# Up projections of a decoder trunk with the tokens as stationary operand

## The chip, the core and the metric

One core of a Trainium2 chip runs the whole program. The metric is the device time of one execution in microseconds (us), the median of several runs. The engines are TensorE (PE, with its weight loads PEld), VectorE (DVE), ScalarE (ACT), GpSimd (POOL) and SyncE (SP); each works through its own queue in order and waits for the others by semaphores.

## The reference

Two layers on 256 tokens of 2048 channels, all in float32. Each has a mixer (layer 0 attention, layer 1 pooling) and then the gated MLP that the change touches, with 5632 hidden features:

```
def conv_ffn(h, w_up, conv_w, conv_b, w_down):
    u = h @ w_up                                  # 2048 -> 2 * 5632
    up = jnp.pad(u, ((0, 0), (CONV_WIDTH - 1, 0), (0, 0)))
    y = conv_b
    for i in range(CONV_WIDTH):                   # 3 taps over the tokens
        y = y + up[:, i:i + S] * conv_w[i]
    a, g = jnp.split(y, 2, axis=-1)
    return (jax.nn.silu(g) * a) @ w_down
```

Ahead of each half of a layer stands an RMS norm with shift and scale from `c @ w_mod[l] + b_mod[l]`, 12288 values per layer; the result of each half is gated by such values too.

## The kernel before

**Number format.** Each float32 operand of a large product is split into a high and a low part (`x_hi` in the fp32r format, `x_lo` the rest), and a product is three matmuls: high by high, high by low, low by high. Weights come in units of 512 rows by 512 columns (1 MB) into four `raw` slots. `split` makes a unit's parts in two halves of 256 rows: ACT copies `raw` to `w_hi`, DVE subtracts for `w_lo`. `w_hi` and `w_lo` have four slots of half a unit, so the split of a half waits until PE has used the half that lies four halves back (`slots_used`, `sub_used`). At step j (while PE is at unit j) ACT and DVE split unit j + 2; the second half of that split waits for the end of unit j.

**Stages of an MLP.** The 11 tiles of 512 hidden features are worked off in blocks of 4, 4 and 3 (`BLOCKS`). A block is first its up projections: for each tile a *pair* of groups (half 0 is `a`, half 1 is `g`), each of four units over the 2048 input channels, so eight steps j = 0 to 7 per pair (`up_pair`). Then its down projections: 16 units (12 in the last block), as one unit per step.

**Up unit before (`unit`, `sub`).** Weight tiles of 128x128 are stationary, 256 tokens move: 48 matmuls of 256 columns. The result has features on partitions and tokens along the free axis, in PSUM banks 2 x half and 2 x half + 1. That is what the convolution over tokens needs: ACT does the last tap with the bias (`conv_last_tap`, four instructions of 128x256), DVE adds the other two taps (`conv_taps`, eight instructions), straight from PSUM.

**Down unit (`unit_tok`).** Tokens are stationary (128 at a time), 512 weight columns move: 24 matmuls of 512 columns; the result has tokens on partitions.

**End of a pair.** At step 7, behind `split` of unit 9 (the next stage's unit 1), follow on ACT and DVE in turn: the taps of `g`, Silu (ACT), the product of both halves (DVE), `g_hi` (ACT) and `g_lo` (DVE). PE doesn't wait there: it goes on with the next pair or with the down units, which wait for `glo_ready` of as many pairs as they need.

**What runs beside it.** In layer 0's MLP, DVE also works off the modulation products of 24 chunks of 512 columns. A chunk has eight pieces (piece 0 on ACT as `first_products`, pieces 1 to 7 on DVE as two multiply-adds each, piece 7 with one addition more), loaded by POOL; PE sums it by `mod_sum`, DVE adds the bias by `mod_bias`. A plan in Python places the pieces: `STEPS` is the free time that it reckons for DVE at each step (in an up pair 3.31 us, less 3.1 at step 3 and less 6.1 at step 7, for the taps and for the end of the pair), and `MLP_AT` gives each step pieces as the free time adds up. At a step the pieces stand on DVE ahead of the split. In layer 1 four chunks stand in the first block, two pieces at each of steps 1, 2, 5 and 6 and the bias at the end of the pair. In the first down stage of each layer PE makes gate rows (`gate_rows`) ahead of the third unit.

Of the kernel before, what the change touches and what calls it, by code (L numbers as in the profile page):

```python
# [34 lines left out]
def decoder_trunk(nc, x, c, w_mod, b_mod, norm_gain, w_attn_in, b_forget, w_attn_out, w_pool,  # L35
# [36 lines left out]
    with ExitStack() as ctx:  # L72
# [65 lines left out]
        junk = work[:, 2048:3072].rearrange("p (a n) -> p a n", a=QT)  # L138
        gated = work[:, 3072:4096].rearrange("p (a n) -> p a n", a=QT)
# [27 lines left out]
        def bank_tile(g2, t):  # L167
            return ps[:, 2 * g2 + t // 2, (t % 2) * 256:(t % 2) * 256 + 256]

# [69 lines left out]
        o_lo = sem("o_lo")  # L239
        conv_act = sem("conv_act")  # L240
# [331 lines left out]
        def _(pe):  # L572
# [25 lines left out]
            def unit_tok(q, j, k0, first, last, act_hi, act_lo, g2, h_need=None):  # L598

                for h in range(2):  # L600
                    if h_need is not None:
# [261 lines left out]
            def mlp(l):  # L863
# [9 lines left out]
                for g0, n in BLOCKS:  # L873
                    last_block = n == 3

                    def up_pair(i):
                        first = isinstance(i, int) and i == g0 == 0
                        for half in range(2):
                            group_slot_free(g + 2 * i + half)
                            if first and half:  # L880
                                pe.wait_ge(t_ready, KT * nm + KT)
                            for ks in range(4):
                                if l == 0:
                                    chunk_sum(q + 2 * i + half, ks)
                                unit(q + 2 * i + half, ks, 4 * ks, ks == 0, ks == 3, h_hi, h_lo, half,
                                     h_need=KT * nm)
                                if first and half == 0 and ks < 2:
                                    transposes(nm, ks + 2)
                        if l == 1 and g0 == 0:
                            mod_sum(i + ch, 0, NH)  # L890

                    if l == 0:
                        for i in range(n):
                            up_pair(i)
                    else:
                        if g0 == 0:
                            up_pair(0)
                        with pe.Fori(int(g0 == 0), n) as i:
                            up_pair(i)
                    q += 2 * n  # L900
                    g += 2 * n
                    if not last_block:
                        for i in range(2):
                            for half in range(2):
                                group_slot_free(g + 2 * i + half)
                                for ks in range(4):
                                    if g0 == 0 and i == half == 0 and ks == 2:
                                        pe.wait_ge(mod_ready, 24 * (l + 1))
                                        gate_rows(2 * l + 1, lambda k: mods[:, 96 * l + G2 + k:96 * l + G2 + k + 1])
                                    chunk_sum(q + 2 * i + half, ks)  # L910
                                    pe.wait_ge(glo_ready, 2 * (gi + g0 + ks + 1))
                                    unit_tok(q + 2 * i + half, ks, 4 * ks, ks == 0, ks == 3, g_hi, g_lo, half)
                        q += 4
                        g += 4
                    else:
                        for cg in range(4):
                            group_slot_free(g + cg)
                            for ks in range(3):
# [3 lines left out]
                                unit_tok(q + u // 4, u % 4, 4 * ks, ks == 0, ks == 2, g_hi, g_lo, cg % 2)  # L922
# [48 lines left out]
        def _(act):  # L971
# [228 lines left out]
            def conv_last_tap(l, used, dst, first_tile, slot, need):  # L1200

                act.wait_ge(sub_used, used)
                act.wait_ge(gg_ready, need)
                for t in range(4):
                    A(dst[:, t, :], bank_tile(slot, t), ACT.Identity,
# [3 lines left out]
            def mlp(l):  # L1209
# [8 lines left out]
                for g0, n in BLOCKS:  # L1218

                    def up_pair(i):  # L1220
                        for half in range(2):
                            for ks in range(4):
# [8 lines left out]
                                if not (first and j < 2):  # L1231
                                    split(q + 2 * i, j + 2)
                                if ks == 3:
                                    conv_last_tap(l, 8 * q + 16 * i + 8 * (half + 1), (ya, yg)[half],
                                                  4 * i + (4 * g0 + FT * half), half,
                                                  2 * i + (2 * (gi + g0) + 1))

                        for b in range(2):
                            act.wait_ge((bank0_free, bank1_free)[b], g + 2 * i + 2)
                            A(yg[:, 2 * b:2 * b + 2, :], yg[:, 2 * b:2 * b + 2, :], ACT.Silu).then_inc(silu_done, 1)  # L1240
                        for b in range(2):
                            act.wait_ge(gg_ready, 2 * i + (2 * (gi + g0) + b + 2))
                            A(g_hi[:, ds(4 * i + 2 * b, 2), :], yg[:, 2 * b:2 * b + 2, :],
                              ACT.Copy).then_inc(ghi_ready, 1)
# [4 lines left out]
                    else:  # L1249
                        if g0 == 0:  # L1250
                            up_pair(0)
                        with act.Fori(int(g0 == 0), n) as i:
                            up_pair(i)
                    q += 2 * n
                    g += 2 * n
                    if n == 4:
                        for i in range(2):
                            for j in range(8):
                                chunk_first(q + 2 * i, j)
                                split(q + 2 * i, j + 2)  # L1260
                                if g0 == i == 0 and j == 1:
# [4 lines left out]
                    else:  # L1266
                        sqrt_table()
                        for u in range(12):
                            chunk_first(q, u)
                            if u < 11 and 4 * q + u + 2 < UNITS:  # L1270
                                split(q + (u + 2) // 4, (u + 2) % 4)
                            if u in (2, 5, 8):
# [16 lines left out]
        def _(dve):  # L1289
# [278 lines left out]
            def conv_taps(l, dst, first_tile, slot, c0):  # L1568

                for b in range(2):  # L1570
                    dve.wait_ge(conv_act, c0 + 2 * b + 2)
                    for tap, sh in ((1, 1), (0, 2)):
                        for t in (2 * b, 2 * b + 1):
                            if tap == 0:
                                dve.wait_ge(conv_tap, c0 + t + 1)
                            i = V.scalar_tensor_tensor(  # L1576
                                dst[:, t, sh:SEQ], bank_tile(slot, t)[:, 0:SEQ - sh],
# [4 lines left out]
                    i.then_inc((bank0_free, bank1_free)[b], 1)  # L1582

            def mlp(l):
# [13 lines left out]
                for g0, n in BLOCKS:  # L1598
                    last_block = n == 3

                    def up_pair(i):
                        for half in range(2):
                            for ks in range(4):
# [17 lines left out]
                        for b in range(2):  # L1621
                            dve.wait_ge(silu_done, 2 * i + (2 * (gi + g0) + b + 1))
                            dve.wait_ge((bank0_free, bank1_free)[b], g + 2 * i + 1)
                            V.tensor_tensor(yg[:, 2 * b:2 * b + 2, :], yg[:, 2 * b:2 * b + 2, :],
                                            ya[:, 2 * b:2 * b + 2, :], ALU.mult).then_inc(gg_ready, 1)
                        for b in range(2):
                            dve.wait_ge(ghi_ready, 2 * i + (2 * (gi + g0) + b + 1))
                            V.tensor_tensor(g_lo[:, ds(4 * i + 2 * b, 2), :], yg[:, 2 * b:2 * b + 2, :],
                                            g_hi[:, ds(4 * i + 2 * b, 2), :].bitcast(F32),
                                            ALU.subtract).then_inc(glo_ready, 1)  # L1630
                        if l == 1 and g0 == 0:
                            mod_bias(i + ch, 1, i + (ch - 24))
# [4 lines left out]
                    else:  # L1637
                        if g0 == 0:
                            up_pair(0)
                        with dve.Fori(int(g0 == 0), n) as i:  # L1640
# [3 lines left out]
                    if g0 == 0:  # L1644
                        dve.wait_ge(mod_ready, 24 * (l + 1))
                    if not last_block:
                        for i in range(2):
                            for j in range(8):
                                chunk_pieces(q + 2 * i, j)
                                split(q + 2 * i, j + 2)  # L1650
                                chunk_bias(q + 2 * i, j)
# [6 lines left out]
                    else:  # L1658
                        for u in range(12):
# [6 lines left out]
                            if u < 11 and 4 * q + u + 2 < UNITS:  # L1666
                                split(q + (u + 2) // 4, (u + 2) % 4)
                            chunk_bias(q, u)
# [91 lines left out]
```

## Time and profile before

| what | value |
| --- | --- |
| median of 3 runs | 2129.35 us (2126.14 to 2129.95) |
| the profiled execution | 2128.03 us |
| its span on the core | 2126.4 us |
| PE busy | 2045.7 us (96%) |
| DVE busy | 1630.7 us (77%) |
| ACT busy | 1013.8 us (48%) |
| mean DMA rate | 262 GB/s |
| layer 0 MLP, about | 525 to 1302 us of the span |
| layer 1 MLP, about | 1356 to 2114 us of the span |

A matmul's time in the profile runs from its start to its modelled end, and the next one starts before that. The rate is therefore read from the distance of starts. Where a line says x8, eight instructions in a row are merged into it. What stands in brackets at its end is the idle time of the engine ahead of it and what ended it.

### The profile page before, as it was taken

What the parts mean: (1) busy time and instruction counts of PE and PEld (TensorE: products, weight loads), DVE (VectorE), ACT (ScalarE), POOL (GpSimd) and SP (SyncE); (2) the same over time, 40 slices, a digit from 0 to 9 for tenths busy, and PEclk for the clock granted to TensorE, in tenths of its full rate; (3) what the DMA queues carried; (4) which work ended last, traced back from release to release, by engine and by line L of the source; (5) the groups of instructions that cost most, each with busy time, mean ns of one, the idle gap of its engine ahead of it and who ended that gap; (6) DMA issues with size and microseconds to landing.
All of it is one profiled execution on the core that took longest, in us unless ns stands there. A gap on an engine that the chain in (4) does not pass through costs nothing.

```text
span 2126.4 us, 37206 instructions
## 1 busy us (share of the span) xinstructions
PE 2045.7 (96%) x13842; PEld 1892.9 (89%) x13842; DVE 1630.7 (77%) x2279; ACT 1013.8 (48%) x1353; POOL 305.3 (14%) x459
## 2 busy tenths in 40 slices
PE   3999989999999999999999999899999999999998
PEld 2778879887999989999899987799988999889997
DVE  5677778987899889898988986888855556555565
ACT  3322755554555544555445455554543445434453
POOL 3233342210022122111221210011000000000000
PEclk8999999999999999999999999999999999999999
DMA  9989889886789899898998884387755555555552
GB/s 331 328 324 333 291 284 327 312 296 214 248 303 328 316 321 339 317 337 303 325 349 314 309 300 144 102 303 261 260 171 190 183 188 181 186 191 177 196 180 99
DMA packets 235548, 556.09 MB, mean 262 GB/s; under 512 B 13992, under 2 KB 15000, under 8 KB 235160
## 3 DMA queue, kind: packets, MB, share of 16 engines
q1 hardware_dynamic: 180120, 352.93, 48.5%
q0 software_dynamic: 55296, 201.35, 26.4%
q8 instruction: 89, 1.46, 0.3%
q14 instruction: 43, 0.35, 0.0%
HBM read 552.14 MB, written 2.10 MB: 261 GB/s over the span
## 4 chain that ended last, share of the span: by engine, by line
PE 84%; DVE 5%; DMA 4%; issue 3%; ACT 3%; POOL 1%; DVEq 0%; ACTq 0%; POOLq 0%; SPq 0%
PE ps L587 16%; PE ps L589 16%; PE ps L588 16%; PE ps L613 10%; PE ps L615 10%; PE ps L614 10%; DMA mraw<-in_w_mod 3%; PE ps L633 2%; PE ps L651 2%; DVE macc L1322 2%; DVE w_lo L1308 1%; PE ps L630 1%; ACT w_hi L973 1%; DMA raw<-in_w_attn_in 1%; ACT work L973 1%
## 5 line engine op out<-in xcount | busy, mean ns | idle before, releaser
L973 ACT ACTIVATE w_hi<-raw 128x1024 fp32r<-128x1024 f32 x640 | 666.9, 1056 | 800.1 <-PE ps L589 486.6
L1308 DVE TENSOR_TENSOR w_lo<-raw,w_hi 128x1024 fp32r<-128x1024 f32 x640 | 765.5, 1222 | 367.6 <-ACT w_hi L973 366.1
L587 PE MATMUL ps<-h_hi,w_hi 128*128 128x256 f32 x3200 | 910.7, 285 | 2.6 <-DVE w_lo L1308 2.1
L588 PE MATMUL ps<-h_lo,w_hi 128*128 128x256 f32 x3200 | 906.1, 283 | 0.0
L589 PE MATMUL ps<-h_hi,w_lo 128*128 128x256 f32 x3200 | 906.0, 283 | 0.0
L587 PEld LDWEIGHTS ps<-h_hi,w_hi 128*128 128x128 f32 x3200 | 614.9, 192 | 4.5 <-issue 3.8
L588 PEld LDWEIGHTS ps<-h_lo,w_hi 128*128 128x128 f32 x3200 | 615.1, 192 | 0.4 <-issue 0.2
L589 PEld LDWEIGHTS ps<-h_hi,w_lo 128*128 128x128 f32 x3200 | 614.8, 192 | 0.0
L1322 DVE SCALAR_TENSOR_TENSOR macc<-mraw,cond,macc 128x512 f32<-128x512 f32 x636 | 439.7, 747 | 52.8 <-DMA mraw<-in_w_mod 34.0
L495 POOL DMA_DIRECT2D mraw<-in_w_mod x366 | 265.7, 726 | 1207.6 <-DVE macc L1322 915.3
L613 PE MATMUL ps<-w_hi,g_hi 128*128 128x512 f32 x832 | 326.0, 392 | 1.7 <-DVE w_lo L1308 1.7
L615 PE MATMUL ps<-w_hi,g_lo 128*128 128x512 f32 x832 | 324.0, 389 | 0.0
L614 PE MATMUL ps<-w_lo,g_hi 128*128 128x512 f32 x832 | 323.8, 389 | 0.0
L613 PEld LDWEIGHTS ps<-w_hi,g_hi 128*128 128x128 f32 x832 | 156.3, 188 | 34.1 <-issue 2.5
L615 PEld LDWEIGHTS ps<-w_hi,g_lo 128*128 128x128 f32 x832 | 156.2, 188 | 33.0
L614 PEld LDWEIGHTS ps<-w_lo,g_hi 128*128 128x128 f32 x832 | 156.3, 188 | 31.6
L1576 DVE SCALAR_TENSOR_TENSOR work<-ps,prm,work 128x255 f32<-128x255 f32 (+1 forms) x352 | 141.1, 474 | 0.0
L973 ACT ACTIVATE macc<-mraw,cond 128x512 f32<-128x512 f32 x96 | 63.8, 713 | 83.9 <-DMA mraw<-in_w_mod 83.8
L973 ACT ACTIVATE work<-ps,prm 128x256 f32<-128x256 f32 x176 | 84.4, 559 | 0.0
L651 PEld LDWEIGHTS ps<-ones,macc 128*128 128x128 f32 x384 | 49.3, 197 | 26.2 <-DVE macc L1326 17.8
L973 ACT ACTIVATE work<-work 128x512 f32<-128x512 f32 (+1 forms) x68 | 40.4, 594 | 64.4 <-DVE work L1576 46.9
L651 PE MATMUL ps<-ones,macc 128*128 128x1 f32 x384 | 47.9, 246 | 22.6 <-DVE macc L1326 16.1
(159 smaller groups left out, 1166.8 us busy)
## 6 DMA issues: line engine op xcount, KB each, us to landing
mraw<-in_w_mod POOLq DMA_DIRECT2D x366, 512.0 KB, 6.2
raw<-in_w_up SPq DMA_DIRECT2D x176, 1024.0 KB, 5.4
raw<-in_w_down SPq DMA_DIRECT2D x88, 1024.0 KB, 5.4
raw<-in_w_attn_in SPq DMA_DIRECT2D x48, 1024.0 KB, 8.2
raw<-in_w_attn_out SPq DMA_DIRECT2D x16, 1024.0 KB, 7.3
work<-in_w_mod POOLq DMA_DIRECT2D x12, 512.0 KB, 8.7
raw<-in_w_pool SPq DMA_DIRECT2D x4, 1024.0 KB, 5.2
pmat<-in_w_mod POOLq DMA_DIRECT2D x6, 512.0 KB, 10.7
```

Source lines behind the costliest of these rows:

```text
L495: pool.dma_start(slot, w_mod[l, 256 * j:256 * j + 256, ds(512 * c_l, 512)] .rearrange("(k p) n -> p k n", p=P)).then_inc(landed, 16)
L587: mm(o, wh, ah, start=st, stop=False, skip_group_check=True)
L588: mm(o, wh, al, start=False, stop=False, skip_group_check=True)
L589: i = mm(o, wl, ah, start=False, stop=last_half and kk == 1, skip_group_check=True)
L613: mm(o, ah, w_hi[:, s, kk, :], start=st, stop=False)
L614: mm(o, ah, w_lo[:, s, kk, :], start=False, stop=False)
L615: i = mm(o, al, w_hi[:, s, kk, :], start=False, stop=sp_)
L651: i = mm(ps[:, 7, 256 + t:257 + t], macc[:, a, 0, t * P:(t + 1) * P], ones[:, 0:1], start=True, stop=True)
L973: return nc.scalar.activation(o, i, f, **kw)
L1308: V.tensor_tensor(w_lo[:, s, :, :], raw[:, j % 4, h * 1024:(h + 1) * 1024].rearrange("p (k n) -> p k n", k=2), w_hi[:, s, :, :].bitcast(F3 ...
L1322: V.scalar_tensor_tensor(macc[:, a, kk, :], mod_slot(c_all, j)[:, kk, :], cond[:, k:k + 1], macc[:, a, kk, :], ALU.mult, ALU.add).then_inc ...
L1576: i = V.scalar_tensor_tensor(dst[:, t, sh:SEQ], bank_tile(slot, t)[:, 0:SEQ - sh], prm[:, ds(first_tile + CWcol(l, tap) + t, 1)], dst[:, t ...
```

## The change

The up units use `unit_tok` as the down units do. Their result has tokens on partitions. ACT copies each group from its two banks to `tk` in SBUF (`token_copy`, two instructions of 128x512, at steps 3 and 7), which frees the banks. PE turns `tk` with eight 128x128 transposes into banks 4 and 5 (`turn`, `turned_tile`); they stand between the two halves of the first unit of the next group. The convolution reads those banks instead: `conv_of(i, 0)` at step 4, and `finish(i)` (the taps of half 1 and the end of the pair) at step 0 of the next pair or of the down stage, on ACT and DVE behind the split of that step. `turn` waits for the copies and for the taps of the group before; the gate rows of the first down stage now also wait for the taps. `STEPS` and `MLP_AT` stay as they are. In layer 1 the first pair of each block is written out instead of looped.

```diff
+            def turn(g, n):
+
+                pe.wait_ge(bank0_free, g + 1)
+                pe.wait_ge(bank1_free, g + 1)
+                for b in range(2):
+                    if not (isinstance(n, int) and n == 0):
+                        pe.wait_ge((conv0_free, conv1_free)[b], n)
+                    for t in (2 * b, 2 * b + 1):
+                        for a in range(QT):
+                            i = nc.tensor.transpose(turned_tile(t)[:, a * P:(a + 1) * P],
+                                                    tk[:, a, t * P:(t + 1) * P], ident[:, :])
+                    i.then_inc(turned, 1)
...
-                                unit(q + 2 * i + half, ks, 4 * ks, ks == 0, ks == 3, h_hi, h_lo, half,
-                                     h_need=KT * nm)
+                                before = None if ks or start and half == 0 else \
+                                    (g + 2 * i + (half - 1), 2 * i + (2 * (gi + g0) + half - 1))
+                                unit_tok(q + 2 * i + half, ks, 4 * ks, ks == 0, ks == 3, h_hi, h_lo, half,
+                                         h_need=KT * nm, between=before)
...
                                     if g0 == 0 and i == half == 0 and ks == 2:
+                                        pe.wait_ge(conv0_free, 2 * (gi + n))
+                                        pe.wait_ge(conv1_free, 2 * (gi + n))
                                         pe.wait_ge(mod_ready, 24 * (l + 1))
...
+            def token_copy(used, slot, n):
 
                 act.wait_ge(sub_used, used)
+                if not (isinstance(n, int) and n == 0):
+                    act.wait_ge(turned, 2 * n)
+                for a in range(QT):
+                    A(tk[:, a, :], ps[:, 2 * slot + a, :], ACT.Copy).then_inc((bank0_free, bank1_free)[a], 1)
...
                                     split(q + 2 * i, j + 2)
                                 if l == 0:
                                     chunk_bias(q + 2 * i, j)
-                                if ks == 3:
-                                    conv_taps(l, (ya, yg)[half], 4 * i + (4 * g0 + FT * half), half,
-                                              8 * i + (8 * (gi + g0) + 4 * half))
...
+                                if j == 0 and not start:
+                                    finish(i - 1)
+                                if j == 4:
+                                    conv_of(i, 0)
```

## Rows read from the trace of the kernel before

**Rows 1.** The page: busy time by engine, and the chain that ended last.
```profile
PE 2045.7 (96%) x13842; PEld 1892.9 (89%) x13842; DVE 1630.7 (77%) x2279; ACT 1013.8 (48%) x1353; POOL 305.3 (14%) x459
PE 84%; DVE 5%; DMA 4%; issue 3%; ACT 3%; POOL 1%; DVEq 0%; ACTq 0%; POOLq 0%; SPq 0%
```

**Rows 2.** Table by stretch: us, busy PE, PEld, DVE, ACT, POOL, clock, DMA.
```profile
811.00:1002.00 191.00, 190.62 (x1593) 190.50 (x1592) 169.49 (x239) 96.61 (x120) 38.03 (x53) 1.00 0.89 319
...
1638.00:1822.00 184.00, 184.00 (x1534) 183.96 (x1533) 109.59 (x137) 87.11 (x104) 0.00 (x0) 1.00 0.56 182
```

**Rows 3.** PE's waits from 520 to 1310: total, times, longest.
```profile
PE ps L587 <- DVE w_lo L1308: 1.1, 2, 0.9
PE ps L613 <- DVE w_lo L1308: 1.0, 2, 0.6
```

**Rows 4.** Timeline of PE: first matmuls of layer 1's second block and stages behind.
```profile
1638.17 0.28 PE L587 MATMUL ps<-h_hi,w_hi 128*128 128x256 f32 x1
...
1822.48 0.40 PE L613 MATMUL ps<-w_hi,g_hi 128*128 128x512 f32 x1
...
1909.55 0.28 PE L587 MATMUL ps<-h_hi,w_hi 128*128 128x256 f32 x1
```

**Rows 5.** Timeline of PE: eight transposes within a stream of matmuls.
```profile
538.33 1.03 PE L682 MATMUL ps<-ident,work 128*128 128x128 f32 x8
539.12 0.37 PE L587 MATMUL ps<-h_hi,w_hi 128*128 128x256 f32 x1
539.32 0.28 PE L588 MATMUL ps<-h_lo,w_hi 128*128 128x256 f32 x1
```

**Rows 6.** Timeline of PE: a column sum within a stream of 512 columns.
```profile
1034.80 0.95 PE L651 MATMUL ps<-ones,macc 128*128 128x1 f32 x8
...
1035.93 0.40 PE L614 MATMUL ps<-w_lo,g_hi 128*128 128x512 f32 x1
```

**Rows 7.** Timeline of PE: the first matmul behind a pair of layer 0.
```profile
622.69 0.28 PE L587 MATMUL ps<-h_hi,w_hi 128*128 128x256 f32 x1
```

**Rows 8.** Timeline of ACT at the same end of a pair.
```profile
622.89 1.06 ACT L973 ACTIVATE w_hi<-raw 128x1024 fp32r<-128x1024 f32 x1 [1.76 <-PE ps L589]
623.85 1.92 ACT L973 ACTIVATE work<-ps,prm 128x256 f32<-128x256 f32 x4
```

**Rows 9.** Timeline of ACT: a copy of 128x512 out of PSUM, and the next.
```profile
1304.21 0.60 ACT L973 ACTIVATE work<-ps 128x512 f32<-128x512 f32 x1 [0.29 <-PE ps L661]
1304.70 0.62 ACT L973 ACTIVATE work<-x_tok 128x512 f32<-128x512 f32 x1
```

**Rows 10.** Timeline of DVE at the end of a pair of rows 7.
```profile
625.19 3.21 DVE L1576 SCALAR_TENSOR_TENSOR work<-ps,prm,work 128x255 f32<-128x255 f32 x8
...
629.70 1.48 DVE L1628 TENSOR_TENSOR g_lo<-work,g_hi 128x512 fp32r<-128x512 f32 x2
631.44 2.36 DVE L1308 TENSOR_TENSOR w_lo<-raw,w_hi 128x1024 fp32r<-128x1024 f32 x2 [0.26 <-ACT w_hi L973]
```

**Rows 11.** Timeline of DVE: a last piece's addition, and three pieces in a row.
```profile
587.23 0.69 DVE L1326 TENSOR_TENSOR macc<-macc 128x512 f32<-128x512 f32 x1
...
983.26 4.06 DVE L1322 SCALAR_TENSOR_TENSOR macc<-mraw,cond,macc 128x512 f32<-128x512 f32 x6
```

**Rows 12.** Timeline of PE: behind the last pair of layer 1's first block.
```profile
1546.61 0.95 PE L651 MATMUL ps<-ones,macc 128*128 128x1 f32 x8
```

**Rows 13.** Timeline of DVE: the bias at the end of that pair.
```profile
1555.29 0.15 DVE L1332 TENSOR_TENSOR mods<-ps,prm 128x4 f32 x1
```

**Rows 14.** Table by stretch behind PE's longest wait, columns as in rows 2.
```profile
522.00:524.00 2.00, 2.00 (x11) 2.00 (x11) 1.02 (x3) 0.73 (x3) 0.00 (x0) 0.50 0.00 0
```

**Rows 15.** Timeline of PE: sixteen transposes behind a long and a short wait.
```profile
521.76 3.65 PE L682 MATMUL ps<-ident,work 128*128 128x128 f32 x16 [5.08 <-ACT work L973]
...
1307.87 2.05 PE L682 MATMUL ps<-ident,work 128*128 128x128 f32 x16 [1.91 <-DVE work L1361]
```

More of the change, by code:

```diff
@@ L596, in unit, with unit_tok @@
                     sub(q, j, h, k0 + 2 * h, last and h == 1, first and h == 0, act_hi, act_lo, g2)
-            def unit_tok(q, j, k0, first, last, act_hi, act_lo, g2, h_need=None):
+            def unit_tok(q, j, k0, first, last, act_hi, act_lo, g2, h_need=None, between=None):
                 for h in range(2):
+                    if h and between is not None:
+                        turn(*between)
                     if h_need is not None:
@@ L876, in up_pair @@
                     def up_pair(i):
-                        first = isinstance(i, int) and i == g0 == 0
+                        start = isinstance(i, int) and i == 0
+                        first = start and g0 == 0
                         for half in range(2):
@@ L911, in mlp @@
                                     pe.wait_ge(glo_ready, 2 * (gi + g0 + ks + 1))
-                                    unit_tok(q + 2 * i + half, ks, 4 * ks, ks == 0, ks == 3, g_hi, g_lo, half)
+                                    before = (g - 1, 2 * (gi + g0 + n) - 1) if i == half == ks == 0 else None
+                                    unit_tok(q + 2 * i + half, ks, 4 * ks, ks == 0, ks == 3, g_hi, g_lo, half,
+                                             between=before)
                         q += 4
@@ L921, in mlp @@
                                 pe.wait_ge(glo_ready, 2 * (gi + g0 + ks + 1))
-                                unit_tok(q + u // 4, u % 4, 4 * ks, ks == 0, ks == 2, g_hi, g_lo, cg % 2)
+                                before = (g - 1, 2 * (gi + g0 + n) - 1) if u == 0 else None
+                                unit_tok(q + u // 4, u % 4, 4 * ks, ks == 0, ks == 2, g_hi, g_lo, cg % 2,
+                                         between=before)
             mlp(0)
@@ L1218, in mlp, with conv_of, finish @@
                 for g0, n in BLOCKS:
+                    def conv_of(i, half):
+                        conv_last_tap(l, 2 * i + (2 * (gi + g0) + half), (ya, yg)[half],
+                                      4 * i + (4 * g0 + FT * half), 2 * i + (2 * (gi + g0) + 1))
+                    def finish(i):
+                        conv_of(i, 1)
+                        for b in range(2):
+                            act.wait_ge((conv0_free, conv1_free)[b], 2 * i + (2 * (gi + g0) + 2))
+                            A(yg[:, 2 * b:2 * b + 2, :], yg[:, 2 * b:2 * b + 2, :], ACT.Silu).then_inc(silu_done, 1)
+                        for b in range(2):
+                            act.wait_ge(gg_ready, 2 * i + (2 * (gi + g0) + b + 2))
+                            A(g_hi[:, ds(4 * i + 2 * b, 2), :], yg[:, 2 * b:2 * b + 2, :],
+                              ACT.Copy).then_inc(ghi_ready, 1)
                     def up_pair(i):
+                        start = isinstance(i, int) and i == 0
                         for half in range(2):
@@ L1232, in up_pair @@
                                     split(q + 2 * i, j + 2)
+                                if j == 0 and not start:
+                                    finish(i - 1)
+                                if j == 4:
+                                    conv_of(i, 0)
                                 if ks == 3:
[L1234 to L1244, printed above, removed]
+                                    token_copy(8 * q + 16 * i + 8 * (half + 1), half,
+                                               2 * i + (2 * (gi + g0) + half))
                     if l == 0:
@@ L1266, in mlp @@
                     else:
-                        sqrt_table()
                         for u in range(12):
@@ L1599, in mlp, with conv_of, finish @@
                     last_block = n == 3
+                    def conv_of(i, half):
+                        conv_taps(l, (ya, yg)[half], 4 * i + (4 * g0 + FT * half),
+                                  8 * i + (8 * (gi + g0) + 4 * half))
+                    def finish(i):
+                        conv_of(i, 1)
+                        for b in range(2):
+                            dve.wait_ge(silu_done, 2 * i + (2 * (gi + g0) + b + 1))
+                            dve.wait_ge((conv0_free, conv1_free)[b], 2 * i + (2 * (gi + g0) + 1))
+                            V.tensor_tensor(yg[:, 2 * b:2 * b + 2, :], yg[:, 2 * b:2 * b + 2, :],
+                                            ya[:, 2 * b:2 * b + 2, :], ALU.mult).then_inc(gg_ready, 1)
+                        for b in range(2):
+                            dve.wait_ge(ghi_ready, 2 * i + (2 * (gi + g0) + b + 1))
+                            V.tensor_tensor(g_lo[:, ds(4 * i + 2 * b, 2), :], yg[:, 2 * b:2 * b + 2, :],
+                                            g_hi[:, ds(4 * i + 2 * b, 2), :].bitcast(F32),
+                                            ALU.subtract).then_inc(glo_ready, 1)
+                        if l == 1 and g0 == 0:
+                            mod_bias(i + ch, 1, i + (ch - 24))
                     def up_pair(i):
+                        start = isinstance(i, int) and i == 0
                         for half in range(2):
@@ L1617, in up_pair @@
                                     chunk_bias(q + 2 * i, j)
-                                if ks == 3:
-                                    conv_taps(l, (ya, yg)[half], 4 * i + (4 * g0 + FT * half), half,
-                                              8 * i + (8 * (gi + g0) + 4 * half))
[L1621 to L1632, printed above, removed]
+                                if j == 0 and not start:
+                                    finish(i - 1)
+                                if j == 4:
+                                    conv_of(i, 0)
                     if l == 0:
```

44 lines of the change are left out of this document (28 added, 16 removed).

## The prediction

> **What bounds the kernel now.** I read the page first: TensorE (PE) is busy 96% of the span and carries 84% of the chain that ended last [rows 1]. Busy time of pipelined matmuls can hide gaps, so next comes the table by stretch: in the up projections PE has no gap, in layer 0 with VectorE (DVE) close behind it, in layer 1 with DVE far from full [rows 2]. The list of PE's waits then shows about 1 us for each of two causes over the whole layer 0 MLP [rows 3]. So the MLPs last as long as PE's spacing of matmuls, and DVE and ScalarE (ACT) deliver just in time. A saving on PE counts in full, and so does any delay on DVE that uses up its slack.
>
> **PE's part, saved.** In layer 1's second block 32 up units run from 1638.17 to 1822.48 and 16 down units from there to 1909.55 [rows 4]: 184.31/32 = 5.76 us and 87.07/16 = 5.44 us. An up unit is 48 matmuls of 256 columns (120 ns each), a down unit 24 of 512 (227 ns) with weights as the moving operand: exactly the form that the up units get. Saved: 0.32 us x 176 units = 55.6 us (with 0.316).
>
> The Trainium skill ("TensorE: Matmul & The Clock Gate", section "Back-to-back issue gap") gives N/2.4 + 2.5 ns for a warm matmul alone; by that, 48 of 256 against 24 of 512 differ by 0.06 us a unit, 10.6 us in all, less than the transposes cost. The rows of both forms differ by five times that, and they decide.
>
> **PE's part, added.** Each of the 44 groups of four up units gets eight 128x128 transposes. Eight of them stand in a stream at 538.33; the second matmul behind them starts at 539.32, 0.99 us later where it would be 0.12 [rows 5]: 0.87 us. The nearest insertion into a stream of 512 columns, eight short passes, takes 1035.93 - 1034.80 - 0.23 = 0.90 us [rows 6]. I take 0.87: 38.3 us; bounds 0.8 and 1.1 give 35 and 48. PE alone gains 55.6 - 38.3 = 17.3 us, 0.79 a pair (46.1 to 45.3).
>
> **Does the turn wait for the copies?** The transposes stand half a unit (2.72 us) into the next group. At a group's end ACT first splits the second half of a weight unit, then would copy. Before, PE began the next pair at 622.69 [rows 7], ACT its split at 622.89 and its next instruction at 623.85 [rows 8]. A 128x512 copy is spaced 0.49 us and lasts 0.60 [rows 9]. Both copies end 1.16 + 0.49 + 0.60 = 2.25 us after the group. With an estimated 0.1 us to PE, 0.35 us are left: nothing is paid. The bound on the other side is 0.5 us x 44 = 22 us, if that slack is missing. The copies add 88 x 0.5 = 44 us to an ACT that is half idle. The convolution's banks are free long before the next turn, since its taps are done some 12 us into a group of 22 (worked out below).
>
> **Where the convolution goes.** This is what decides. Before, the last taps, Silu, product and hi/lo split of a pair ("finish") stood behind the pair's last step. They now stand one step later, behind the split of step 0 of the next pair. The planner's plan of modulation pieces (STEPS, MLP_AT) isn't changed. It charges step 7 with 6.1 us for the finish and therefore puts no pieces on the step behind it; step 1 is not spared.
>
> Call E the end of the unit behind whose splits the finish stands. Before, E = 622.69: DVE's taps start at 625.19, g_lo ends at 631.18, the next w_lo starts at 631.44 [rows 10]. So DVE is free at E + 8.5. After, the same chain starts from the end of unit 0 of the next pair, since the split ahead of it waits for that end. What is next on DVE: the pieces of step 1, then w_lo for unit 3, which PE starts at E + 10.88. With 1.23 for w_lo and 0.1 to PE, about 1.0 us is left for pieces. A piece is 4.06/3 = 1.35 us, the last of a chunk 0.69 more [rows 11]. By the plan step 1 holds two pieces (2.7) behind five finishes (pairs 3, 5, 6, 9 and the second down stage), a last one and one (3.4) behind three (pairs 1, 7, 10), three (4.0) behind one (pair 2). PE waits 5 x 1.7 + 3 x 2.4 + 3.0 = 18.7 us. The first down stage is spared: its gate rows lie ahead of unit 3.
>
> Behind that DVE is late. From w_lo to w_lo of the next unit it needs 2.28 us and the pieces between; PE gives 5.44. Three pieces (pairs 1, 3, 6) or a last one and one (pair 5) at step 2 leave 0.2 to 0.9 us late: 2.8 us together. The taps of half 0, now at step 4 (DVE free at E + 5.7), leave 3.8 us for step 5: pairs 3 and 4 have 4.7 there, pairs 6 and 9 have 4.0: 2.5 us. Three column sums of PE fall into these waits instead of into the stream: -2.7 us. Layer 0: 18.7 + 2.8 + 2.5 - 2.7 = 21.3 us. For bounds I let the 1.0 us left for pieces be 1 us more or less (DVE idles 21.5 us in a stretch of four pairs [rows 2], which may lie better or worse): nine finishes and the steps behind them then give 10 and 33.
>
> **Block ends.** In the last block of each layer the third down unit needs the last pair's g_lo: ready at E + 8.6, wanted at E + 5.44. That is 3.2 us in layer 0 and 3.5 in layer 1, where the chain is longer: there the bias of a chunk starts at 1555.29 [rows 13], 8.68 us behind the end of its pair at 1546.61 [rows 12]. That bias sits in the finish, and PE's gate rows wait for it ahead of the third unit of layer 1's first down stage: 3.5 us. In layer 0 they wait only for the taps: 0.4. Behind three finishes of layer 1's first block ACT makes first products before the split: 0.6 each, 1.8. Layer 1's other pairs have no pieces and 0.5 us of slack. Sum 12.4 us.
>
> **Clock.** A wait of 5.08 us left PE at 1.2 GHz for a while: granted 0.50 at 522 to 524 [rows 14], and 16 transposes took 3.65 us. After a wait of 1.91 us they took 2.05 [rows 15]. So three waits of about 3.5 us may cost between 0 and 2 us each; I take 1, since they lie between the rows: 3 us.
>
> **Sum.** -17.3 + 21.3 + 12.4 + 3 = +19.4 us. The profiled execution took 2128.03 (span 2126.4 and 1.6 around it), so 2147.4; the median of the runs, 2129.35, lies 1.3 above it: about 2148.
>
> **Rivals.**
> 1. Forecast: PE's gain is eaten by late weights. 2136 to 2162 with the bounds above (layer 0 by 11 us each way, the clock by 3). Chance 0.60.
> 2. Faster: DVE's lateness never reaches PE. The place is w_lo of unit 3; it turns the sign if chain plus pieces fit into 10.88 us, or if the waits stay below 17 us altogether. Then PE's sum stands alone, 2112 (2105 to 2125). For it: PE hardly waited before, though DVE was now and then late. Against it: 8.5 + 2.7 + 1.3 = 12.5 is over 10.9 by rows. 0.13. Half of the waits, a draw (2125 to 2134): 0.12.
> 3. The turn waits as well. ACT gets to the copies later than I reckon, or PE must start from an empty queue behind the wait: up to 22 us more, 2162 to 2182. For it: only 0.35 us of slack. Against: ACT's split begins 0.2 us after the group's end [rows 8], so ACT isn't late there. 0.13.
> 4. The change doesn't do what it says: the wide form isn't quicker in the up units, its matmuls standing 240 ns apart, twice the 120 of now. Then the saving of 55.6 us is gone: 2204. The same form at 227 ns in the down units [rows 4] speaks against it. 0.02. The Trainium skill's gap rule, named above, would give nearly this; by that rule 45 of the 55.6 us are gone.
>
> **How the numbers follow.** The predicted time is that of the first. The range takes in it, most of the draw and the start of the third: 2127 to 2166. About 0.2% (4 us) is what a measurement of this kernel can tell from no change; faster is rival 2 (0.13), same the draw (0.12), slower the rest (0.75).
>
> **What would show it.** Matmuls of 512 columns 227 ns apart in the up units; eight transposes costing 0.87 us, with no wait for ACT ahead of them; PE waits for w_lo of 1.7 to 3 us at the fourth unit of nine pairs or stages of layer 0; waits for g_lo at both last blocks and for the modulation bias in layer 1. Layer 1's blocks without pieces should be 0.8 us a pair shorter, layer 0's pairs longer. PE waits under 17 us in total prove me wrong towards faster; waits for the copies towards slower.

## Result and the profile after

The changed kernel takes 2151.4 us (median of four executions, 2148.7 to 2157.3) beside 2127.7 of the kernel before (four executions): a ratio of 1.0117 with a 95% interval of 1.0100 to 1.0134. It is slower by 1.2%; 2148 was forecast. The profiled execution took 2152.66 us with a span of 2151.1 us, 24.7 us more than the span before.

The page of the changed kernel, busy time and chain:

```profile
PE 2047.0 (95%) x9970; PEld 1715.8 (80%) x9970; DVE 1628.0 (76%) x2279; ACT 1060.9 (49%) x1446; POOL 307.2 (14%) x459
...
PE 79%; DVE 10%; ACT 4%; issue 4%; DMA 3%; POOL 1%; DVEq 0%; ACTq 0%; POOLq 0%
```

Beside [rows 1], PE has 3872 instructions fewer and yet the same busy time, and its share of the chain fell from 84 to 79%, while DVE's doubled from 5 to 10%. The same busy time is no contradiction to quicker units: it also holds the transposes and stretches at half clock.

The list of PE's waits in the changed kernel (total, times, longest), layer 0's MLP and then layer 1's:

```profile
PE ps L622 <- DVE w_lo L1360: 14.4, 12, 2.6
...
PE ps L622 <- DVE g_lo L1666: 2.9, 1, 2.9
...
PE ps L683 <- ACT work L1003: 1.5, 1, 1.5
PE ps L673 <- DVE macc L1378: 0.8, 1, 0.8
...
PE ps L622 <- DVE w_lo L1360: 3.2, 5, 1.1
PE ps L683 <- DVE mods L1384: 3.0, 1, 3.0
PE ps L622 <- DVE g_lo L1666: 2.9, 1, 2.9
```

Where [rows 3] had 2 us, layer 0 now has 19.6, 14.4 of it for late weights (`w_lo`), and layer 1 has 9.1, of which 1.7 stand in its start, where the kernel before has 1.0.

The timeline of PE in the changed kernel, two turns (each follows a group's end) in layer 1's second block and two first matmuls of units between them:

```profile
1688.50 1.03 PE L636 MATMUL ps<-ident,work 128*128 128x128 f32 x8
...
1692.12 0.39 PE L622 MATMUL ps<-w_hi,h_hi 128*128 128x512 f32 x1
...
1697.56 0.39 PE L622 MATMUL ps<-w_hi,h_hi 128*128 128x512 f32 x1
...
1710.93 0.39 PE L624 MATMUL ps<-w_hi,h_lo 128*128 128x512 f32 x1
1711.16 1.03 PE L636 MATMUL ps<-ident,work 128*128 128x128 f32 x8
1711.95 0.48 PE L622 MATMUL ps<-w_hi,h_hi 128*128 128x512 f32 x1
```

Nothing stands in brackets: no wait ahead of the transposes. A unit of 24 matmuls takes 5.44 us, 0.2268 each. From turn to turn 22.66 us pass; 96 matmuls at 0.2268 are 21.77, so a turn costs 0.89 us. A pair takes 45.3 us where it took 46.1 [rows 4]. PE's own part came out as worked out; the loss is elsewhere.

Where it is, by the timeline, as distances between the first matmuls of stages:

| us | before | after |
| --- | --- | --- |
| layer 0, three up blocks | 526.1 | 534.7 |
| layer 0, down stages, to the transposes behind | 256.3 | 267.9 |
| layer 1, three up blocks | 514.0 | 507.0 |
| layer 1, first two down stages | 177.8 | 184.5 |
| all the rest of the span | 652.2 | 656.9 |

The last row's 4.7 us lie in layer 1's last down stage, where PE waits for `g_lo`.

### The profile page after: what moved, and what is told of

The parts are those of the page before. It is cut to its first block, busy times and chain, and to the rows that moved or that the text cites. A ratio compares the mean times of both kernels' runs of the same rounds, so it can differ in the third digit from the quotient of the medians.

```text
span 2151.1 us, 29542 instructions
## 1 busy us (share of the span) xinstructions
PE 2047.0 (95%) x9970; PEld 1715.8 (80%) x9970; DVE 1628.0 (76%) x2279; ACT 1060.9 (49%) x1446; POOL 307.2 (14%) x459
## 4 chain that ended last, share of the span: by engine, by line
PE 79%; DVE 10%; ACT 4%; issue 4%; DMA 3%; POOL 1%; DVEq 0%; ACTq 0%; POOLq 0%
PE ps L622 22%; PE ps L624 22%; PE ps L623 22%; DVE w_lo L1360 2%; DVE macc L1374 2%; DVE work L1628 2%; PE ps L655 2%; PE ps L636 2%; PE ps L673 2%; DMA mraw<-in_w_mod 2%; ACT w_hi L1003 1%; ACT work L1003 1%; PE ps L594 1%; PE ps L595 1%; PE ps L596 1%
## 5 line engine op out<-in xcount | busy, mean ns | idle before, releaser
L622 PE MATMUL ps<-w_hi,h_hi 128*128 128x512 f32 x1536 | 611.6, 398 | 17.7 <-DVE w_lo L1360 16.2
L624 PE MATMUL ps<-w_hi,h_lo 128*128 128x512 f32 x1536 | 603.1, 393 | 0.0
L623 PE MATMUL ps<-w_lo,h_hi 128*128 128x512 f32 x1536 | 602.4, 392 | 0.0
L622 PEld LDWEIGHTS ps<-w_hi,h_hi 128*128 128x128 f32 x1536 | 291.3, 190 | 83.6 <-issue 21.3
L624 PEld LDWEIGHTS ps<-w_hi,h_lo 128*128 128x128 f32 x1536 | 290.6, 189 | 62.2
L623 PEld LDWEIGHTS ps<-w_lo,h_hi 128*128 128x128 f32 x1536 | 291.4, 190 | 59.0 <-issue 0.5
L594 PE MATMUL ps<-h_hi,w_hi 128*128 128x256 f32 x384 | 111.3, 290 | 0.0
L595 PE MATMUL ps<-h_lo,w_hi 128*128 128x256 f32 x384 | 109.3, 285 | 0.0
L596 PE MATMUL ps<-h_hi,w_lo 128*128 128x256 f32 x384 | 109.3, 285 | 0.0
L1003 ACT ACTIVATE work<-ps 128x512 f32<-128x512 f32 (+1 forms) x134 | 71.7, 580 | 26.1 <-PE ps L683 9.4
```

Source lines behind the costliest of these rows:

```text
L594: mm(o, wh, ah, start=st, stop=False, skip_group_check=True)
L595: mm(o, wh, al, start=False, stop=False, skip_group_check=True)
L596: i = mm(o, wl, ah, start=False, stop=last_half and kk == 1, skip_group_check=True)
L1003: return nc.scalar.activation(o, i, f, **kw)
```

## Experiments

The theory: the finish, put behind the split of the next pair's step 0 while the plan still reckons it at step 7, makes `w_lo` of the fourth unit late. The rivals: the turn stands in the way (its waits, its banks), or the wide form itself is dearer beside other work.

**The order alone, without the wide form.** The kernel before, with taps and finish moved as the change moves them (shown for ACT; DVE likewise):

```diff
-                                if ks == 3:
-                                    conv_last_tap(...)
-                        ... Silu, product, split of the pair
+                                if j == 0 and not start:
+                                    finish(i - 1)
+                                if j == 4:
+                                    conv_of(i, 0)
```

> The kernel before with the order of the changed one alone: taps of half 0 at step 4, finish behind the split of step 0 of the next pair or stage; up units, PSUM banks and plan as before, no copies, no transposes. Theory (the later finish costs, the wide form gains): PE waits at unit 3 in layer 0 (about 1.0 to 2.4 us each at nine places), at both block ends (about 3 us) and at layer 1's gate rows (about 3 us), with drops of the clock: 2145 to 2162 us, so slower than the kernel before and perhaps slower than the changed one. Rival (the loss comes from the transposes, the copies or the wide matmuls): within 4 us of the kernel before.

Measured: 2152.9 us (2147.6 to 2154.1), 1.0124 of before (1.0099 to 1.0148), as long as the whole change. Its list of PE's waits, layer 0's MLP and then layer 1's:

```profile
PE ps L587 <- DVE w_lo L1317: 7.9, 12, 2.0
...
PE ps L613 <- DVE g_lo L1623: 2.9, 1, 2.9
PE ps L661 <- ACT work L972: 1.8, 1, 1.8
PE ps L613 <- DVE w_lo L1317: 1.4, 1, 1.4
...
PE ps L661 <- DVE mods L1341: 2.9, 1, 2.9
PE ps L613 <- DVE g_lo L1623: 2.9, 1, 2.9
```

The same causes, with no turn and no wide form in the up units: the order makes the loss, and the rivals are out as its main cause. The waits for `w_lo` in the up units are about half as long, since an up unit of 5.76 us leaves DVE 0.32 more than one of 5.44; that of the second down stage is 1.4 in both kernels. So the up blocks of layer 0 take 534.9 us here and 534.7 with the wide form: nothing of what PE saved is left there. Part of it went to the clock: by the table by stretch the changed kernel lost some 3.4 us at 1.2 GHz in these blocks (near 593 and 644 us), and this run none. In layer 1 they take 514.3 and 507.0: there the saving arrived, in the second and the third block (the first takes 191.7 and 191.5).

**The plan follows the finish.** The changed kernel, with the 3.1 charged at step 4 instead of 3 and the 6.1 at step 0 behind each pair:

```diff
-            STEPS += [5.76 - 2.45, 5.76 - 2.45, 5.76 - 2.45, 5.76 - 2.45 - 3.1,
-                      5.76 - 2.45, 5.76 - 2.45, 5.76 - 2.45, 5.76 - 2.45 - 6.1] * n
+            for pair in range(n):
+                STEPS += [5.76 - 2.45 - (6.1 if pair else 0.0)] + [5.76 - 2.45] * 3 + \
+                         [5.76 - 2.45 - 3.1] + [5.76 - 2.45] * 3
...
+            STEPS[-4 * n] -= 6.1
```

> The changed kernel with the plan of the modulation pieces told where the taps and the finish now stand: the 3.1 us charge moved from step 3 to step 4, the 6.1 us charge from step 7 to step 0 of the next pair or down stage. Step 1 behind a finish then holds no pieces. My theory (pieces of step 1 stand on VectorE between a finish and the split for unit 3, so PE waits there): the nine waits of 1.0 to 2.7 us at unit 3 in layer 0 vanish, with them the drops of the clock at pairs 1 and 2; the waits at both block ends and for layer 1's bias stay. 2126 to 2136 us. Rival (VectorE in layer 0 has simply too much work for the shorter pairs, wherever the pieces stand): the waits move to other steps, 2145 us or more.

Measured: 2136.9 us (2134.6 to 2141.1), 1.0063 of before (1.0039 to 1.0088), some 11 to 15 us less than the changed kernel, but a little over the range I gave. Its list of PE's waits in layer 0's MLP:

```profile
PE ps L638 <- ACT work L1005: 7.1, 2, 4.5
...
PE ps L624 <- DVE w_lo L1362: 1.1, 1, 1.1
```

The waits for `w_lo` went from 14.4 to 1.1 us: that they come from pieces behind the finish is shown. But two waits of the turn are new. ACT's and then PE's timeline at the longer one:

```profile
953.66 1.33 ACT L1005 ACTIVATE macc<-mraw,cond 128x512 f32<-128x512 f32 x2 [7.27 <-DMA mraw<-in_w_mod]
954.89 1.99 ACT L1005 ACTIVATE w_hi<-raw 128x1024 fp32r<-128x1024 f32 x2
956.79 1.06 ACT L1005 ACTIVATE work<-ps 128x512 f32<-128x512 f32 x2
```
```profile
957.94 1.36 PE L638 MATMUL ps<-ident,work 128*128 128x128 f32 x8 [4.50 <-ACT work L1005]
```

The new plan put a chunk's first products on a step with copies. They wait 7.27 us for their data, and the split and the copies stand behind them in ACT's queue. So the turn does wait for the copies when something blocks ACT; that is a wait that I hadn't named.

**The same plan, with the copies ahead of the first products.**

```diff
-                                if l == 0:
+                                if l == 0 and ks < 3:
                                     chunk_first(q + 2 * i, j)
...
                                     token_copy(...)
+                                    if l == 0:
+                                        chunk_first(q + 2 * i, j)
```

> The kernel of e1_plan, with ScalarE's first products at steps 3 and 7 of an up pair put behind the token copies instead of ahead of the split. In e1_plan the new plan put first products on steps 3 and 7, where ScalarE waited 5.5 and 7.3 us for their loads with the token copies queued behind, and PE waited 2.6 and 4.5 us ahead of two turns. Theory: both waits and the drop of the clock behind the longer one vanish, about 8 us less than e1_plan, 2126 to 2131 us. Rival (the loads are late for VectorE's pieces as well, and PE waits for w_lo instead): within 3 us of e1_plan.

Measured: 2131.9 us (2130.0 to 2136.1), 1.0018 of before (1.0008 to 1.0028), just above the range. Both waits of the turn are gone. Layer 0's up blocks take 517.9 us, 16.8 less than in the changed kernel and 8.2 less than before. That is most of the 10.9 that PE saves in three such blocks (3.9, 3.9 and 3.1 by layer 1's blocks without pieces, where the last turn of a block stands in the down stage). What it still loses to before lies behind the blocks' ends: `g_lo` twice 2.9, the bias 3.0, the gate rows 1.5, the turns in the down stages and the clock.

**The finish between the two halves of a split.** The changed kernel with its plan as it is; only the order within step 0 is changed (ACT; DVE and the down stages likewise):

```diff
-                                if not (first and j < 2):
+                                if j == 0 and not start:
+                                    split(q + 2 * i, j + 2, (0,))
+                                    finish(i - 1)
+                                    split(q + 2 * i, j + 2, (1,))
+                                elif not (first and j < 2):
                                     split(q + 2 * i, j + 2)
-                                if j == 0 and not start:
-                                    finish(i - 1)
```

> The changed kernel, plan unchanged, with the finish between the two halves of the split of step 0 instead of behind both: on ScalarE and VectorE it no longer waits for the end of unit 0. Theory (the chain from the end of unit 0 is what comes too late): g_lo is done about 11.6 us after the pair instead of 14.8, the block-end waits and layer 1's wait for the bias vanish, of the nine waits in layer 0 at most three of up to 1.4 us stay. 2111 to 2122 us, faster than the kernel before. Rival (VectorE is full in layer 0): layer 0 stays as long as in the changed kernel, 2137 us or more.

Measured: 2111.0 us (2108.7 to 2112.9), 0.9934 of before (0.9911 to 0.9956): faster than both kernels. Its list of PE's waits for `w_lo`, layer 0's MLP and then layer 1's, and DVE's timeline behind the pair for which the changed kernel is read below:

```profile
PE ps L622 <- DVE w_lo L1368: 2.1, 3, 1.1
...
PE ps L622 <- DVE w_lo L1368: 1.7, 2, 1.1
```
```profile
859.08 3.20 DVE L1636 SCALAR_TENSOR_TENSOR work<-ps,prm,work 128x255 f32<-128x255 f32 x8
...
863.59 1.48 DVE L1674 TENSOR_TENSOR g_lo<-work,g_hi 128x512 fp32r<-128x512 f32 x2
865.33 1.23 DVE L1368 TENSOR_TENSOR w_lo<-raw,w_hi 128x1024 fp32r<-128x1024 f32 x1 [0.25 <-ACT w_hi L1003]
866.47 2.73 DVE L1382 SCALAR_TENSOR_TENSOR macc<-mraw,cond,macc 128x512 f32<-128x512 f32 x4
```

Unit 0 ends at 860.2 here (the turn's 856.59, and 0.90 and half a unit of 2.72 behind it), so the taps begin 1.1 us ahead of that end; in the changed kernel they begin 2.4 behind it. Those 3.5 us are the second half of the split, which waits for the end of unit 0 and stood ahead of the finish. No wait for `g_lo`, the bias or the gate rows is left. The up blocks take 518.6 and 504.6 us, 7.5 and 9.4 less than before: most of PE's saving (10.9 in each) arrives in both layers, with the plan of pieces untouched. So the late place of the finish is enough for a cause, and the plan is only one way to pay it off.

**Two more copies ahead of the token copies.** Two copies of 128x256 into a spare tile delay the token copies by half a microsecond:

```diff
                 for a in range(QT):
+                    A(spare[:, a, :], ps[:, 2 * slot + a, 0:256], ACT.Copy)
+                for a in range(QT):
                     A(tk[:, a, :], ps[:, 2 * slot + a, :], ACT.Copy)...
```

> The changed kernel with two copies of 128x256 more, to a spare tile, ahead of each group's two token copies on ScalarE: 0.6 to 0.9 us more ahead of the turn. Theory (the turn has 0.35 to 0.5 us of slack behind the copies): PE now waits 0.1 to 0.5 us ahead of nearly every one of the 44 turns, 5 to 22 us more than the changed kernel. Rival (the slack is larger, ScalarE doesn't matter): no wait, within 4 us of the changed kernel.

Measured: 2153.9 us (2152.2 to 2157.3), 1.0134 of before (1.0113 to 1.0156); its span is 4.6 us over that of the changed kernel. By the total alone that is below the theory's range and near the rival's. Its timelines of ACT and of PE at a turn in one of layer 1's loops say more:

```profile
1708.96 0.63 ACT L1004 ACTIVATE spare<-ps 128x256 f32<-128x256 f32 x2
1709.49 1.08 ACT L1004 ACTIVATE work<-ps 128x512 f32<-128x512 f32 x2
```
```profile
1710.29 0.39 PE L625 MATMUL ps<-w_hi,h_lo 128*128 128x512 f32 x1
1710.81 1.09 PE L637 MATMUL ps<-ident,work 128*128 128x128 f32 x8
```

The turn starts 0.52 us after the matmul ahead of it instead of 0.23: 0.29 us late. No wait is listed, since that matmul's modelled end lies 0.39 behind its start; the 0.13 left are shorter than any wait in these lists. The copies end at 1710.57, so 0.24 us pass here from ACT to PE.

Read in this way, PE's timeline has three kinds of turns. Of the 44, 13 are 0.29 to 0.32 us late, all in layer 1's loops, where a pair's code is written once for several pairs. Another 18 are 0.16 late (one 0.21), with 0.10 us from ACT to PE: those of layer 0, and in layer 1 those of the first pairs and at the blocks' ends. The other 13 start in time, because a column sum or a wait ahead of the group's first unit gives ACT longer. So 31 turns are late, 6.7 us together, where I expected nearly all 44.

Layer 1's second up block takes 182.6 us instead of 180.4, which is 0.31 a turn on average for its seven. All up blocks and the down stages inside the MLPs add 10 us, of which by an estimate from the table by stretch some 3 are the clock's: PE ran at 1.2 GHz near 983 us, where the changed kernel did not, and longer near 1582. The total shows half of the 10, because PE enters the MLP 4.1 us earlier in this profile than in that of the changed kernel, and layer 0's last down stage with the boundary behind it is 2.9 us shorter. There the changed kernel ran at 1.2 GHz for a while and this run did not; both differences lie away from the turns. So the theory holds by the rows, near the lower end of its range, and the total wouldn't have decided it. The slack comes out at about 0.38 us where 0.10 pass from ACT to PE, and at 0.24 in layer 1's loops.

**The bias ahead of the finish in layer 1.** One line moved:

```diff
                     def finish(i):
+                        if l == 1 and g0 == 0:
+                            mod_bias(i + ch, 1, i + (ch - 24))
                         conv_of(i, 1)
...
-                        if l == 1 and g0 == 0:
-                            mod_bias(i + ch, 1, i + (ch - 24))
```

> The changed kernel with layer 1's bias of a chunk ahead of the finish on VectorE instead of at its end. Theory (PE's gate rows of layer 1's first down stage wait for the last bias): that wait of 3.0 us falls to the 0.4 us that the taps need, and the drop of the clock behind it goes: 3 to 5 us less than the changed kernel. Rival (the gate rows wait for the taps anyway): less than 1 us.

Measured: 2145.7 us (2144.9 to 2146.5), 1.0079 of before (1.0065 to 1.0093). By the medians that is 5.7 us less than the changed kernel, by the ratios 8: more than I expected. Layer 1's first down stage goes from 96.6 to 92.2 us, 4.4 less. Most of the rest of the profiles' difference, 3.1 us, lies in layer 0's last down stage, which the edit doesn't touch: the changed kernel ran at 1.2 GHz behind its wait for `g_lo`, and this run didn't. The timeline of PE at the gate rows, in the changed kernel and then in this one:

```profile
1582.55 5.44 PE L683 MATMUL ps<-ident,mods 128*128 128x128 f32 x32 [3.04 <-DVE mods L1384]
1587.74 0.48 PE L622 MATMUL ps<-w_hi,g_hi 128*128 128x512 f32 x1
```
```profile
1576.92 3.81 PE L683 MATMUL ps<-ident,mods 128*128 128x128 f32 x32 [0.21 <-issue]
...
1580.48 0.47 PE L622 MATMUL ps<-w_hi,g_hi 128*128 128x512 f32 x1
```

The 32 transposes take 5.19 us up to the next matmul behind the wait, and 3.56 without it. So the wait costs 4.4 us: 2.8 by the idle time (3.04 less 0.21), 1.6 through the clock behind it.

## Why the prediction was right

The forecast's case came in. Its steps against what was measured, for the profiled executions (the same sum as in the prediction):

| term, us | predicted | measured |
| --- | --- | --- |
| PE: wide form less turns | -17.3 | -16.5 (22 pairs x 0.75) |
| layer 0: fourth units, with the column sums | +16.0 | +13.1 |
| layer 0: behind them, steps 2 and 5 | +5.3 | +1.0 |
| `g_lo` at the last blocks | +6.7 | +5.8 |
| bias and gate rows of layer 1 | +3.5 | +3.0 |
| gate rows of layer 0 | +0.4 | +1.5 |
| layer 1, first block | +1.8 | +1.5 |
| start behind each wait, not listed as idle | 0 | +4.3 (estimate, 17 x 0.25) |
| clock | +3 | +10.4 |
| sum | +19.4 | +24.1 (span: +24.7) |

The sign and the causes were right. That the time came within 4 us is in part luck: the waits that were over-sized (late weights, steps 2 and 5, `g_lo`, the bias, layer 1's first block) are 8.9 us off together, and the terms that were too small or left out (PE, the gate rows, the starts, the clock) 13.6 us the other way.

**Units, transposes, copies.** All three held: 0.227 us per matmul, 0.89 per turn where 0.87 was taken, no wait for the copies. The Trainium skill ("TensorE: Matmul & The Clock Gate", section "Back-to-back issue gap") gives 0.216 us for a 512-column matmul by its formula for an isolated one. By that the wide form would save an estimated 0.06 us a unit, less than the turns cost. The trace does not agree: it has 0.227 us and a saving of 0.75 a pair behind the turns. At a pair's end in layer 1's second block the two copies are this row (ACT, changed kernel):

```profile
1845.61 1.07 ACT L1003 ACTIVATE work<-ps 128x512 f32<-128x512 f32 x2
```

The next stage's first matmul started at 1844.44; the copies end 2.24 us later, 2.25 forecast. My estimate of 0.1 us from ACT to PE, for which the prediction had no row, came out at most turns of the run with two more copies (0.10). In layer 1's loops it is 0.24, so the slack there is about 0.24, not 0.35.

**Late weights.** They stand where they were forecast: the fourth unit of the pairs 1, 2, 3, 5, 6, 7, 9 and 10 and of the second down stage. DVE's and then PE's timeline of the changed kernel behind pair 4, where the finish and two pieces come together:

```profile
875.94 3.21 DVE L1628 SCALAR_TENSOR_TENSOR work<-ps,prm,work 128x255 f32<-128x255 f32 x8
...
880.45 1.48 DVE L1666 TENSOR_TENSOR g_lo<-work,g_hi 128x512 fp32r<-128x512 f32 x2
881.85 2.73 DVE L1374 SCALAR_TENSOR_TENSOR macc<-mraw,cond,macc 128x512 f32<-128x512 f32 x4
884.50 2.35 DVE L1360 TENSOR_TENSOR w_lo<-raw,w_hi 128x1024 fp32r<-128x1024 f32 x2
```
```profile
884.15 0.39 PE L624 MATMUL ps<-w_hi,h_lo 128*128 128x512 f32 x1
885.87 0.47 PE L622 MATMUL ps<-w_hi,h_hi 128*128 128x512 f32 x1 [1.32 <-DVE w_lo L1360]
886.17 0.40 PE L623 MATMUL ps<-w_lo,h_hi 128*128 128x512 f32 x1
```

Unit 0 ended at 873.50 (884.38, when unit 3 was due, less 10.88). The chain is done at 881.85, 8.35 behind that; the prediction had 8.5. Unit 3 starts 1.49 us late by the distance of starts, where 1.7 was forecast; the list shows 1.32, for it counts from the modelled end. Behind a wait the first distance is 0.30 instead of 0.227. These two make the 0.25 us a wait that the prediction left out. In the three places with a column sum the sum fills part of the wait, as forecast (2.4 less 0.9; listed 1.0 to 1.3).

**Steps 2 and 5.** This term was over-sized: 1.0 us listed instead of 5.3. At step 2 pairs 3 and 6 came as reckoned: the next unit starts 6.24 us after the one that had waited, 0.80 later than 5.44, where 0.9 was forecast and 0.52 is listed. Behind pair 1 PE itself ran at half clock, so the lateness of DVE didn't show. At step 5 DVE is late, but not PE. DVE's and PE's timeline in pair 3:

```profile
717.28 2.35 DVE L1360 TENSOR_TENSOR w_lo<-raw,w_hi 128x1024 fp32r<-128x1024 f32 x2
```
```profile
717.91 0.95 PE L673 MATMUL ps<-ones,macc 128*128 128x1 f32 x8
718.72 0.49 PE L622 MATMUL ps<-w_hi,h_hi 128*128 128x512 f32 x1
```

The first of the two `w_lo` ends half way through the 2.35, and the unit due at 717.91 would have waited for it until about 718.7. A column sum stands just there and takes 0.81 us, which it had cost before as well. The prediction counted column sums as filling the waits at the fourth units alone; they do it here too, in pairs 3 and 4.

**Gate rows of layer 0.** I had them wait for the taps. ACT's timeline shows what they wait for, and PE's behind it:

```profile
738.25 1.99 ACT L1003 ACTIVATE w_hi<-raw 128x1024 fp32r<-128x1024 f32 x2
740.14 1.54 ACT L1003 ACTIVATE work<-ps 128x512 f32<-128x512 f32 x3
```
```profile
740.77 1.16 PE L683 MATMUL ps<-ident,mods 128*128 128x128 f32 x8 [1.46 <-ACT work L1003]
```

The copies that empty the gate rows' banks stand in ACT's queue behind the finish and a split. The finish now stands one step closer ahead of them, and I had not listed what is queued behind it on ACT.

**Clock.** This is the term that was mis-sized most. I took 1 us for each of three long waits. The table by stretch of the changed kernel (columns as in [rows 2]):

```profile
592.00:596.00 4.00, 2.97 (x9) 2.41 (x10) 4.00 (x6) 0.65 (x1) 0.73 (x2) 0.72 0.93 349
644.00:648.00 4.00, 4.00 (x12) 3.16 (x12) 3.62 (x5) 3.08 (x4) 1.20 (x2) 0.62 0.93 280
884.00:888.00 4.00, 2.68 (x13) 1.92 (x12) 4.00 (x5) 2.22 (x3) 1.35 (x2) 1.00 0.60 155
...
1264.00:1268.00 4.00, 4.00 (x11) 3.03 (x11) 4.00 (x6) 2.13 (x4) 1.45 (x2) 0.50 0.28 62
1584.00:1588.00 4.00, 4.00 (x23) 4.00 (x23) 0.94 (x1) 1.50 (x3) 0.00 (x0) 0.62 0.37 98
```

Counting (1 - granted clock) x 4 us over stretches of 4 us from 500 us on gives 19.6 us for the changed kernel and 9.2 for the one before: 10.4 more, an estimate of what 1.2 instead of 2.4 GHz costs there. The falls stand behind the waits near 593, 644, 1263, 1582 and 2082 and at the boundary near 1327. But the waits of 1.3 and 1.4 us at 885, 934, 1032, 1171 and 1219 left the clock at 1.00. What tells the wait at 593 (1.26 us, with a fall) from that at 885 (1.32, without) stays open. So does the fall at 1327, behind a wait of 1.9 us that the kernel before has as well, without one. Nor does the same wait always bring a fall. Behind the wait of 2.9 us for `g_lo` in layer 0 the changed kernel lost 3.4 us so, the run with the copies ahead of the first products 1.7, and the four others that have this wait nothing. So how much of the 10.4 the change brings and how much is this one execution's, the profiles can't tell.

**Rivals.** The forecast case's 2136 to 2162 doesn't follow from its own terms: 11 and 3 us each way of 2148 give 2134 at the low end. "DVE's lateness never reaches PE" fell as such, but the run with the finish between the halves is that case: 2111 us beside the 2112 worked out for it. That the turn waits for the copies did not come for this kernel; the run with the plan moved shows that it could have by a way that I hadn't seen, a product that waits for its data ahead of the copies. That the wide form isn't quicker is out by the 0.227 us.

## What to carry to other kernels

When a chain of an engine that is just in time moves to another step, look at what stands ahead of it there and what that waits for: 3.5 us of waiting for the end of a unit decided between 1.2% slower and 0.7% faster. A saving on the engine that bounds the time also shortens the time that the engine feeding it has, so in a stage where both are nearly full it may bring nothing, as in layer 0's up blocks with the late finish. And a change's total can hide its mechanism behind unrelated shifts of a few microseconds; the length of one undisturbed stage shows it.

## What the hardware did that I had not expected

- Waits of PE between 1.3 and 3.0 us were at some places followed by a stretch at 1.2 GHz that cost about 1.7 us, over 3 behind `g_lo` in layer 0, and the same wait was not followed by one in every run. Taking the wait for the bias away brought 4.4 us where 3.0 were listed.
- From the end of ACT's copy to the first transpose that reads it 0.10 us pass at the late turns of layer 0 and 0.24 in layer 1's loops; why they differ is open. From DVE's `w_lo` to its matmul it is 0.15 (one half of 1.22 from 884.50, to 885.87).
- A late start of up to 0.16 us is not seen as idle at all, as a 512-column matmul's modelled end lies 0.39 us behind its start and the next may start after 0.23; 31 turns that were 0.16 to 0.32 us late showed no wait for ACT.
